# A four-layer decoder trunk: modulation blocks, carried conv columns and mLSTM seams

### What does this kernel compute?

```python
def trunk(x, c, ...):                 # x (8, 2048, 1024), c (8, 1024), 4 layers
    cond = silu(c)
    for layer in range(4):
        mod = cond @ ada_w[layer] + ada_b[layer]        # 6*1024 values per sequence
        sh1, sc1, g1, sh2, sc2, g2 = split(mod, 6)
        h = rms_norm(x, norm_mix_g[layer]) * (1 + sc1) + sh1
        y = short_conv_mixer(h) if layer % 2 == 0 else mlstm_mixer(h)
        x = x + (1 + g1) * y
        h = rms_norm(x, norm_ffn_g[layer]) * (1 + sc2) + sh2
        u = causal_dwconv(h @ w_up, conv_w) + conv_b     # width 3, 2*2816 channels
        g, val = split(u, 2)
        x = x + (1 + g2) * ((silu(g) * val) @ w_down)
    return rms_norm(x, final_norm_g)
```

### What does the change do?

Two thirds of the modulation blocks that are worked in FFN phases move to VectorE: of the up to six blocks of such a phase, two stay in the up stage on TensorE (after ring blocks 4 and 8) and four go to the down stage (after ring blocks 13 to 16, where the kernel before used 14 and 16 only). For these four the transposed weights (`ada_t`, prepared on the host) are loaded, 128 outputs on the partitions by 1024 inputs, and VectorE multiplies by silu(c), laid out on all partitions, and sums each row; up to two of the five steps of a block run after each x update. With them 24 of 48 blocks are VectorE's. In half 1 of the up stage, ScalarE adds the carried conv columns as the bias of two single-column operations, and VectorE's small add goes. Bias and (1 + ...) are applied to the modulation block by block. In the mLSTM phase the transposition of chunk 3 comes earlier, those of chunks 4 to 7 take the next free bank, and two modulation blocks move from half 0 of layer 1 to half 1.

```diff
         acc_v = rs_v[:, 1, :]
         ssum_v = cv_([2, 512], BF16)
+        cond_b = cv_([D], BF16)
...
+        c_tmp = view(work, 45056, [D], F32)
+        S.dma("sp", c_tmp, dr["c_rows"], crow_sem)
...
+            if kc < 0:
+                dst = ring[:, s, :, :].rearrange("p k n -> p (k n)").rearrange("p (m k) -> p m k", m=4)
+                S.dma("pool", dst, src, ring_sem[s], writes=[ring[:, s, :, :]])
...
+        def wblock_rows(w_ap, r0):
+            src = w_ap[r0:r0 + 512, :].rearrange("(m p) k -> p m k", p=128)
+            blocks.append((src, -1, 1024))
+            return len(blocks) - 1
...
                     S.group(psa[:, q:q + 1], wchunks(slot, m), [condT[:, k:k + 1] for k in range(NCH)])
                 done_block(bi)
-            def finalize(lo, hi):
...
+                finish(j, psa)
+
+            def consume_dve(j, bi):
+                slot = use_block(bi).rearrange("p k n -> p (k n)").rearrange("p (m k) -> p m k", m=4)
+
+                def one(m):
+                    q = 4 * j + m
+                    S.stt_acc(slot[:, m, :], slot[:, m, :], cond_b, mods[:, slot_l, q:q + 1])
+                    if m == 3:
+                        done_block(bi)
+                return [lambda m=m: one(m) for m in range(4)] + [lambda: finish(j, mods[:, slot_l, :])]
+
+            def finish(j, src):
+                lo, hi = 4 * j, 4 * j + 4
+                S.tt(mods[:, slot_l, lo:hi], src[:, lo:hi], params[:, pb + P_ADAB + lo:pb + P_ADAB + hi], ALU.add)
+                a8 = mods[:, slot_l, hi - 8:hi]
+                if j in (3, 9):
+                    pg = P_NMG if j == 3 else P_NFG
+                    S.stt(a8, a8, 1.0, params[:, pb + pg:pb + pg + 8], ALU.add, ALU.mult)
+                if j in (5, 11):
+                    S.ts(a8, a8, 1.0, None, ALU.add)
...
-            spots = (2, 4, 6, 8, 14, 16)
+            spots = {4: False, 8: False, 13: True, 14: True, 15: True, 16: True}
...
+            def ada_tick():
+                for _ in range(2):
+                    if ada_q:
+                        ada_q.pop(0)()
+
             def ada_step(extra):
+                while ada_q:
+                    ada_q.pop(0)()
                 if extra is None:
                     return
...
+                a, aj, abi, on_dve = extra
+                if on_dve:
+                    ada_q.extend(a[2](aj, abi))
+                else:
+                    a[1](aj, abi)
...
+                if li == 0 and hf == 0:
+                    S.act(cond_b, c_tmp, AF.Silu)
...
+                    for i in range(2):
+                        S.tt(corr_u[:, :, i], corr_u[:, :, i], params[:, pb + P_FCB:pb + P_FCB + NUP], ALU.add)
...
-                    slot = use_block(bi)
+                    slot = use_block(bi, hold=1 if ada_q else 0)
...
-                        S.act(acc, psf[:, o:o + 1024], AF.Identity, scale=w2, bias=bc)
+                        if hf == 0:
+                            S.act(acc, psf[:, o:o + 1024], AF.Identity, scale=w2, bias=bc)
+                        else:
+                            for e in range(2):
+                                S.act(acc[:, e:e + 1], psf[:, o + e:o + e + 1], AF.Identity, scale=w2, bias=corr_u[:, q, e:e + 1])
+                            S.act(acc[:, 2:1024], psf[:, o + 2:o + 1024], AF.Identity, scale=w2, bias=bc)
...
-                        if hf == 1:
-                            S.tt(acc[:, 0:2], acc[:, 0:2], corr_u[:, q, :], ALU.add)
...
                             xupdate(pb_ap, mc, hf, t2, gate)
+                            ada_tick()
...
-            late = ada_parts(li) if li == 1 and hf == 0 else None
+            late = ada_parts(li) if li == 1 and hf == 1 else None
...
-                    pt = ps[:, bank, :].bitcast(BF16)
+                    pt = (next_bank() if bank is None else ps[:, bank, :]).bitcast(BF16)
...
                     else:
                         o_group()
+                        step_t(3)
                     step_num(c)
...
-                    if c >= 4:
+                    if 4 <= c < 7:
                         step_t(c - 4)
...
-                hooks = [(lambda c=c: step_t(c, (0, 1, 2, 3)[c - 4])) for c in range(4, 8)]
+                hooks = [(lambda c=c: step_t(c, None)) for c in range(4, 8)]
```

More of the change, by code:

```diff
@@ L277, in build_program @@
     dr["ada_w"] = nc.dram_tensor("ada_w", [nl, D, 6 * D], F32, kind="ExternalInput").ap()
+    dr["ada_t"] = nc.dram_tensor("ada_t", [nl, 6 * D, D], F32, kind="ExternalInput").ap()
+    dr["c_rows"] = nc.dram_tensor("c_rows", [128, D], F32, kind="ExternalInput").ap()
     dr["ffn_w_up"] = nc.dram_tensor("ffn_w_up", [nl, D, 2 * DFF], F32, kind="ExternalInput").ap()
@@ L348, in build_program @@
         tmpn_v = cv_([2, 512], F32)
-        acc_v = cv_([512], F32)
+        acc_v = rs_v[:, 1, :]
         ssum_v = cv_([2, 512], BF16)
+        cond_b = cv_([D], BF16)
         cv_ = Carver(0)
@@ L391, in build_program @@
         st_sem = S.dma_sem("st")
+        crow_sem = S.dma_sem("crow")
         S.dma("sp", params[:, :], dr["params"], misc_sem)
@@ L414, in issue_next @@
             s = i % NS
-            if isinstance(src, tuple):
+            if kc < 0:
+                dst = ring[:, s, :, :].rearrange("p k n -> p (k n)").rearrange("p (m k) -> p m k", m=4)
+                S.dma("pool", dst, src, ring_sem[s], writes=[ring[:, s, :, :]])
+            elif isinstance(src, tuple):
                 for n, part in enumerate(src):
@@ L477, in ada_parts, with reg @@
             psa = ps[:, 4, 448:496]
-            def reg(j):
+            def reg(j, on_dve=False):
+                if on_dve:
+                    return wblock_rows(dr["ada_t"][li], j * 512)
                 return wblock(dr["ada_w"][li], 0, D, j * 512, 512)
@@ L487, in consume @@
                 done_block(bi)
-            def finalize(lo, hi):
[L490 to L499, removed]
+                finish(j, psa)
[16 more added lines that the diff above has]
+                    S.ts(a8, a8, 1.0, None, ALU.add)
+            return reg, consume, consume_dve
         ada0 = ada_parts(0)
@@ L511, in run @@
                     ada0[1](j, bi)
-                ada0[2](0, 16)
                 for c in range(NCH):
@@ L721, in run @@
                         ada0[1](aj, abi)
-                        if aj in (5, 9):
-                            ada0[2](*((16, 24) if aj == 5 else (24, 40)))
                 outproj(wo, hf, md, side, lambda k, t2: yb_sc[:, k, t2 * TT:(t2 + 1) * TT])
@@ L750, in with_ada @@
                     a, aj = todo.pop(0)
-                    extra = (a, aj, a[0](aj))
+                    extra = (a, aj, a[0](aj, spots[nblk[0]]), spots[nblk[0]])
                 seq.append((entry, extra))
@@ L765, in ffn_phase @@
             assert not todo
+            ada_q = []
+            def ada_tick():
+                for _ in range(2):
+                    if ada_q:
+                        ada_q.pop(0)()
             def ada_step(extra):
+                while ada_q:
+                    ada_q.pop(0)()
                 if extra is None:
                     return
[L770 to L779, removed]
+                a, aj, abi, on_dve = extra
+                if on_dve:
+                    ada_q.extend(a[2](aj, abi))
+                else:
+                    a[1](aj, abi)
             def run():
                 early = []
+                if li == 0 and hf == 0:
+                    S.act(cond_b, c_tmp, AF.Silu)
                 if tail:
@@ L959, in run @@
                     late[1](11, b_late[1])
-                    late[2](40, 48)
                 v_slot = [use_block(b_v[0]), use_block(b_v[1], hold=1)]
@@ L1191, in _launch @@
         "ada_w": np.ascontiguousarray(inp["ada_w"][l0:l1]),
+        "ada_t": np.ascontiguousarray(np.asarray(inp["ada_w"][l0:l1]).transpose(0, 2, 1)),
         "ffn_w_up": np.ascontiguousarray(inp["ffn_w_up"][l0:l1]),
@@ L1205, in _launch @@
         m["params"] = params_list[b]
+        m["c_rows"] = np.ascontiguousarray(np.broadcast_to(np.asarray(inp["c"][b], np.float32)[None, :], (128, D)))
         in_maps.append(m)
```

### What does the profiler show before the change?

How to read it: one execution, slowest core, us unless ns; L and a number is a source line. 1 busy time by engine, 2 the same in 40 slices (tenths; PEclk the granted TensorE clock), 3 DMA queues, 4 the chain that set the end, 5 groups by cost and what they waited for, 6 DMA issues and landing times.

```text
span 2942.3 us, 45411 instructions; the slowest of 8 cores (2933.2 to 2942.3 us)
## 1 busy us (share of the span) xinstructions
PE 2863.6 (97%) x15696; PEld 1354.4 (46%) x15696; DVE 1988.0 (68%) x2681; ACT 1209.7 (41%) x1908; POOL 948.4 (32%) x859
## 2 busy tenths in 40 slices
PE   3999999999999999999999999999999999999998
PEld 1444444444454544444444444444445454444443
DVE  1677676787564667678766767668866565766874
ACT  3233452453444345335422335425526352552551
POOL 1110352353252435326310014405414252440540
PEclk9999999999999999999999999999999999999999
DMA  9987677677835357666674548576662616556543
GB/s 172 149 108 104 95 101 109 100 106 103 114 44 74 58 86 115 94 100 106 102 102 64 82 71 123 89 111 95 103 100 41 90 27 101 79 76 94 88 66 115
DMA packets 291952, 276.48 MB, mean 94 GB/s; under 512 B 9744, under 2 KB 284432, under 8 KB 291728
## 3 DMA queue, kind: packets, MB, share of 16 engines
q0 software_dynamic: 283232, 256.00, 60.2%
q1 hardware_dynamic: 8496, 17.58, 2.0%
HBM read 521.15 MB, written 8.39 MB: 180 GB/s over the span
## 4 chain that ended last, share of the span: by engine, by line
PE 95%; DMA 2%; DVE 1%; ACT 1%; issue 1%; POOL 0%; another core or an unknown queue 0%; DVEq 0%; ACTq 0%; POOLq 0%
PE ps L228 95%; DMA ring<-ada_w 2%; PE ps L237 1%; DMA ring<-ml_w_in 0%; ACT work L188 0%; DVE work L201 0%; DVE x_sb L201 0%; ACT h_sb L188 0%; DVE work L191 0%; POOL work L215 0%; DVEq L261 0%; POOL ring L242 0%; ACT L188 0%; DVE work L222 0%
## 5 line engine op out<-in xcount | busy, mean ns | idle before, releaser
L228 PE MATMUL ps<-h_sb,ring 128*128 128x512 bf16 x8192 | 1794.9, 380 | 8.3 <-ACT h_sb L188 5.0
L228 PEld LDWEIGHTS ps<-h_sb,ring 128*128 128x128 bf16 x8192 | 792.5, 98 | 959.5 <-issue 18.8
L201 DVE SCALAR_TENSOR_TENSOR work<-ps,params_sb,work 128x1023 bf16<-128x1023 f32 x704 | 902.2, 1282 | 280.1 <-ACT halo_u L188 160.4
L228 PE MATMUL ps<-work,ring 128*128 128x512 bf16 x3712 | 811.8, 379 | 4.6 <-DVE work L191 4.6
L188 ACT ACTIVATE work<-ps,params_sb 128x1024 bf16<-128x1024 f32 x352 | 423.6, 1203 | 702.7 <-PE ps L228 702.7
L194 POOL TENSOR_TENSOR work<-work 128x1024 bf16<-128x1024 bf16 (+2 forms) x288 | 511.8, 1791 | 390.5 <-ACT work L188 359.2
L201 DVE SCALAR_TENSOR_TENSOR x_sb<-ps,mods,x_sb 128x512 f32<-128x512 f32 x480 | 359.4, 750 | 346.4 <-PE ps L228 336.0
L228 PEld LDWEIGHTS ps<-work,ring 128*128 128x128 bf16 x3712 | 360.8, 98 | 437.2 <-issue 5.2
L188 ACT ACTIVATE h_sb<-work,mods 128x512 bf16<-128x512 f32 x192 | 138.2, 722 | 400.9 <-DVE work L201 383.8
L188 ACT ACTIVATE work<-ps 128x512 bf16<-128x512 f32 (+3 forms) x352 | 178.4, 521 | 236.6 <-PE ps L228 224.5
L188 ACT ACTIVATE work<-work 128x1024 bf16<-128x1024 bf16 (+4 forms) x224 | 211.3, 943 | 110.1 <-DVE work L191 90.3
(11 more groups left out here) (67 smaller groups left out, 1102.2 us busy)
## 6 DMA issues: line engine op xcount, KB each, us to landing
ring<-ffn_w_up POOLq DMA_DIRECT2D x80, 1024.0 KB, 11.7
ring<-ada_w POOLq DMA_DIRECT2D x48, 1024.0 KB, 10.8
ring<-ffn_w_down POOLq DMA_DIRECT2D x30, 1024.0 KB, 9.5
ring<-ml_w_in POOLq DMA_DIRECT2D x24, 1024.0 KB, 10.5
ring<-sc_w_in POOLq DMA_DIRECT2D x32, 512.0 KB, 8.9
ring<-ffn_w_down POOLq DMA_DIRECT2D x16, 768.0 KB, 8.4
x_sb<-xT SPq DMA_DIRECT2D x32, 256.0 KB, 13.8
ring<-sc_w_in POOLq DMA_DIRECT2D x8, 1024.0 KB, 10.8
```

What stands on the lines that cost most here:

```text
L201: return self.op("dve", lambda e: e.scalar_tensor_tensor(out=out, in0=in0, scalar=scalar, in1=in1, op0=op0, op1=op1), reads, [out])
L228: return self.op("pe", lambda e: e.matmul(out, lhsT=lhsT, rhs=rhs, start=start, stop=stop), [lhsT, rhs], [out], mark=mark)
```

### How long did it take before?

| quantity | value |
|---|---|
| median of 3 runs | 2941.8 us |
| the profiled execution's own time | 2943.89 us |
| span of its slowest core | 2942.3 us |
| spans of the 8 cores | 2933.2 to 2942.3 us |
| mean granted TensorE clock | 0.997 to 0.998 |
| TensorE busy | 2863.6 us (97%) |
| VectorE busy | 1988.0 us (68%) |
| ScalarE busy | 1209.7 us (41%) |
| GpSimd busy | 948.4 us (32%) |
| TensorE's share of the chain that ended last | 95% |

### What was predicted before the run?

The prediction took TensorE, busy in 97% of the span, to bound the kernel everywhere outside the head. Its sum was 2942 - 19 (modulation blocks) - 6 (seams) + 4 (down stages and bank 4) = 2921 us, range 2907 to 2943.

### Did it help?

The kernel now needs 0.51% less time.

The changed kernel takes 2930.4 us (median of 6 runs) against 2942.1 us for the kernel before; the ratio is 0.9949, with a 95% interval of 0.9937 to 0.9962. In two of the six runs of either kernel the cores of at least one die show a lower granted clock and the time is 6% to 20% longer, so the ratios, and all times from here on, are of the other runs: 2927.2 us against 2941.9 us. That is 14.7 us by these medians and 15 us by the ratio (0.0051 x 2942). The runs of the changed kernel spread from 2923.8 to 2930.8 us, wider than those of the kernel before (2941.2 to 2942.2 us).

The account below looks back on a forecast made before the run.

Parts of the forecast that it names:

- 24 blocks of 0.80 us leave TensorE's stream: TensorE, busy in 97% of the span: twenty-four modulation blocks of 0.80 us each leave, 19 us less.
- The seams take back about half of their waits, 6 us: mLSTM seams, waits of 4.6, 4.0 and 2.8 us: earlier transposition and free banks take back about half, 6 us.
- Half a microsecond per down stage, 3 us in all: Down stage, transfer against TensorE: 13.8 us against 13.9, and 12.1 against 10.4; allowed half a microsecond per stage, 3 us.
- 1 us for the reads of PSUM bank 4: Waits on bank 4, now read back after each modulation block: 1 us allowed.
- The small VectorE adds go and the ScalarE columns come, off the path: 93 us of small VectorE adds go and ScalarE columns come; both off the path, so no term in the sum.
- VectorE in the down stage: Updates, row sums of about 1.28 us and norm steps: 14 us against 13.9 and 10.4; seven banks absorb about 4 us.
- The strongest other side, 168 us of weight waits: Late slots make TensorE wait some 7 us at four blocks in six down stages: 3085 us; slower by over 2%: 0.04.

### Why was the prediction right in direction and too low by a third of a per cent?

The main cause of the measured outcome is TensorE time. Column matmuls of 24 modulation blocks left an engine that was busy 97% of the span, and took 0.80 us per block, 19 us, with them. A second part are the mLSTM seams (the transpositions that were moved), 7 us. About 12 us came back in two places (16 us on the slowest core), both waits of TensorE that the change itself made. The forecast was 2921 us, 21 us below the kernel before; measured were 2930.4 us and a ratio of 0.9949 (15 us). With the two waits at their measured size on the slowest core, 9.4 and 6.7 us instead of 3 and 1, the prediction's own sum is 2942 - 19 - 7 + 16 = 2932 us, and that execution took 2930.8.

- **24 blocks of 0.80 us leave TensorE's stream: right.** TensorE's busy time fell by 16.8 us as a mean of six cores with complete records, and by 20.0 us once the half-speed stretch described below was taken away too. With all blocks on TensorE in the same places, the ratio to the kernel before was 0.9995, against 0.9949 with the row sums: 13.5 us, which is the 19 us less the 5.5 us by which the waits for weights grew. The price is that of small matmuls: 0.80 us for 32 of them is 25 ns each. The Trainium skill, page "TensorE: Matmul & The Clock Gate", section "Wait — 56ns, not 53.3ns?", states that start-to-start does not drop below about 25 ns however few columns a matmul has; this trace agrees.
- **The seams take back about half of their waits, 6 us: right.** With the transpositions moved and nothing else, the ratio was 0.9974 (0.9962 to 0.9986), 7.7 us. By the waits it is 11.4 us less 4.5, 6.9 us: two waits of 4.6 and 4.0 us went, one grew by 1.7.
- **Half a microsecond per down stage, 3 us in all: the mechanism was right, the size was off.** The sum had shown that behind the short weight block of the down stage (six chunks instead of eight) 12.1 us of transfer stand against 10.4 us of TensorE, and in the first down stage the first wait came just behind that block. They measured 5.7 us as a mean of the cores, 1.2 on one and 9.4 on the slowest. The prediction had no term for the spread of the cores, and the time is that of the slowest. What the prediction did not see is the order: VectorE gives a slot back some 8 us after the block's turn (at 471.9 us in the first down stage, where TensorE, given the same block, did at 464.5), so that a modulation load is issued 6 us ahead of the very weights that have the least slack. With all blocks on TensorE the waits were 0.2 us at the same bytes. With the sums cut to a sixteenth, which gives the slot back 4 us sooner and still behind time, they stayed at 4.7 us. With two blocks of each down stage one place later (and the late read of bank 4, next item) they were zero on all cores, and the kernel took 2917 us against 2923 us without that move. It takes both, the late slot and the order.
- **1 us for the reads of PSUM bank 4, where the modulation sums of TensorE are collected: the step that failed.** The change applies the bias block by block, so VectorE reads bank 4 between TensorE's column matmuls and its next two small matmuls into the same bank, and the kernel's own bookkeeping orders every access to a bank. In layer 1 VectorE was still in the sums of the norm (until 914.8 us), and TensorE, done with its columns at about 911.8, stood for 3.3 us, as it did on every core. Behind the wait the granted clock was at its lower level: the same eight matmuls took 3.60 us instead of 1.89. Together it cost 6.70 us on the slowest core (5.1 to 6.7 over the cores), where 1 was allowed; the prediction had no term for the clock. With that read put off until after block 11, wait and dip were gone and the ratio was 0.9933.
- **The small VectorE adds go and the ScalarE columns come, off the path: agrees, not isolated.** ScalarE has 352 operations of 348 ns more, 104 us. No wait of TensorE in any trace names them. They had no run of their own; all blocks on TensorE against the seams alone leaves them, by the ratios, nothing beyond some 5 us either way.
- **VectorE in the down stage: right.** The row sum was estimated at 1.28 us and took 1.22 plus 0.08 us for the accumulator's read. In the first down stage VectorE had no idle time from 477.4 to 502.6 us and then waited for TensorE again. The x updates lagged without one wait of TensorE for them, as the prediction had counted on with its seven banks.
- **The strongest other side, 168 us of weight waits: did not come.** It took four stalls of 7 us per down stage; measured was at most 9.4 us in all six.

What did not come out as thought is the change without its other parts. With the seams, the late blocks and the conv columns put back as they were and only the row sums and the block-by-block bias left in, the ratio was 0.9999. There the wait on bank 4 was 6.0 us with its own dip of the clock, the slowest core had 10.7 us of waits for down weights and 4.0 us for mLSTM weights (1.0 in the changed kernel), and no seam gave anything back. The row sums' 19 us of TensorE time was there, and the waits took it. In the whole change the ratios add up: -7.7 us for the seams, +6.2 us for the new places and the block-by-block bias with its wait, -13.5 us for the row sums, together -15 us. How much of the difference in weight waits is chance between executions stays open.

### What carries over to other kernels?

When work leaves the busiest engine for another one, two things come with it: the buffers that the other engine now gives back, and any shared bank that it now reads. List the loads in the order of issue and look for the one with the least slack; a load released late must not stand just ahead of it. And place a read of a shared PSUM bank behind the last matmul that needs the bank soon, because the busy engine can pay for such a wait a second time in its clock, as it did here.

### What did the runs show of the hardware that was not expected?

- A single wait of TensorE of 3.3 us, in an otherwise full stream, was followed on all eight cores by a stretch at the lower clock (0.83 to 0.91 of full speed in a window of 20 us) and cost 1.8 to 3.4 us beyond itself; with all blocks on TensorE the same wait had a dip on all eight cores again. Around the end of the 6.0 us wait a window of 10 us had 0.66. Shorter waits were not alike. In the traces of the kernel before, the changed one, the row sums alone, all blocks on TensorE and the two with the read of bank 4 put off, no wait from 1.4 to 2.0 us was followed by a dip in the next 8 us. Of the 20 waits for weights between 2.0 and 3.3 us, 11 were (granted clock 0.79 to 0.81 in these 8 us) and 9 were not; the shortest with a dip was 2.07 us, the longest without one 3.26 us. The Trainium skill, page "TensorE: Matmul & The Clock Gate", section "HAM oscillation — how this bites in real kernels", describes such a drop behind waits for a DMA; here the same is seen behind a wait for VectorE.
- Eight cores that run the same program on the same bytes differed by a factor of eight in their waits for weights (1.2 to 9.4 us) in stretches where the DMA engines were busy (share 0.91 from 460 to 505 us on core 4), and agreed within 0.1 us in every wait for an engine.
